# Layer 2's first gate row and its partner computed side by side and copied out unscaled; layer 1's MLP with last groups of two and six rows

### Which function is being tuned?

```python
# layer 1, second half: squared-relu MLP, 1024 -> 4096 -> 1024, and a layer norm
x = layer_norm(ALPHA * x + squared_relu_mlp(x, w_ff1[l], w_ff2[l]), ln2_g[l], ln2_b[l])

# layer 2, first half: 16 meta tokens put in front, rms norm, input product, gate
n = rms_norm(h, mix_norm_g)
z = n @ w_in.astype(h.dtype)
a, gate, c_q, c_kv, k_r = jnp.split(z, [...], axis=-1)
u = a * jax.nn.sigmoid(gate)
u = causal_depthwise_conv(u, conv_w, conv_b)      # 31 taps
```

### Which lines change?

In layer 1 the groups have four rows six times, then two (rows 24 and 25), then six (rows 26 to 31). The half-by-half last group therefore has six rows, and its weights are read twice, which adds two weight tiles. Three, two and two steps of the filling stand at the stages of the norm instead of two, one and one. The scratch areas of the second norm move to other memory.

```diff
-    NORM2 = (2, 1, 1)
+    NORM2 = (3, 2, 2)
...
+    def rows_of(self, g):
+        return range(4 * g, 4 * g + 4) if g < 6 else range(24, 26) if g == 6 else range(26, 32)
+
     def pe_project(self, t, g, half=None):
-        ks = range(4 * g, 4 * g + 4)
+        ks = self.rows_of(g)
```

```diff
+    def pe_first(self, t):
+        k, x2_ready, products = self.k, self.ffn.x2_ready, []
+        for name, col in (("gate", 512), ("a", 0)):
+            ...
+            p, before = k.claim((name, 0), 3, 348)
+            ...
+        for p, tile in products:
+            for c in range(8):
+                t.wait_ge(x2_ready, c + 1)
+                step(p, tile, 0, c)
+        for c in range(8):
+            t.wait_ge(x2_ready, 8 + c + 1)
+            for p, tile in products:
+                step(p, tile, 1, c)
+                ins = step(p, tile, 2, c)
+                if c == 7:
+                    k.close(t, ins, p, True)
+        self.pe_ones(t, ("rms",), self.total, self.ffn.x2_total, 14, self.rms_sum)
...
-        for c in range(2):
-            self.pe_gate(t, c)
+        self.pe_first(t)
+        k.label(("a", 0))
+        self.pe_gate(t, 1)
...
     def act_gate(self, a, c):
         p = self.k.products["gate", c]
         self.k.cast(a, p.tiles)
         if c == 0:
+            for name, out in (("gate", self.sig), ("a", self.u_pad[:, 0, CONV2 - 1:])):
+                p = self.k.products[name, 0]
+                a.wait_ge(*p.done)
+                a.copy(thirds_of(out), self.k.view(p), inc=p)
             self.act_root(a, ("rms",), self.rms, 1, D)
-        a.wait_ge(*p.freed)
+            a.wait_ge(self.gate_scaled, 1)
+        else:
+            a.wait_ge(*p.freed)
         a.act(self.sig, self.sig, ACT.Sigmoid, inc=self.gate_sig)
...
     def dve_gate(self, v, c, branch):
         k = self.k
         p = k.products["gate", c]
-        v.wait_ge(*p.done)
         if c == 0:
             self.dve_root(v, ("rms",), self.rms, self.M[2], 1, D)
-        v.settle()
-        v.tt(thirds_of(self.sig), k.view(p), thirds_of(self.rms), ALU.mult, inc=p)
+            v.wait_ge(*p.freed)
+            v.tt(self.sig, self.sig, self.rms, ALU.mult, inc=self.gate_scaled)
+        else:
+            v.wait_ge(*p.done)
+            v.settle()
+            v.tt(thirds_of(self.sig), k.view(p), thirds_of(self.rms), ALU.mult, inc=p)
...
-        p = k.products["a", c]
-        v.wait_ge(*p.done)
-        v.tt(thirds_of(self.u_pad[:, c, CONV2 - 1:]), k.view(p), thirds_of(self.sig), ALU.mult, inc=p)
+        p, u = k.products["a", c], self.u_pad[:, c, CONV2 - 1:]
+        if c == 0:
+            v.wait_ge(*p.freed)
+            v.tt(u, u, self.sig, ALU.mult)
+        else:
+            v.wait_ge(*p.done)
+            v.tt(thirds_of(u), k.view(p), thirds_of(self.sig), ALU.mult, inc=p)
```

More of the change, by code:

```diff
@@ L34 @@
 N_BLOCKS = (
-    8 * (1 + 4 * 4 + 4) + 2 * 8 * 8 + 2 * 8 * 32 + 2 * 8 * 4
+    8 * (1 + 4 * 4 + 4) + 2 * 8 * 8 + 2 * 8 * 32 + 2 * 8 * 5
     + 8 * 14 + 4 * 2 * 2 + 8 * 3 + 8 * 8 + 3 * 8 * 22
@@ L905, in __init__ @@
         self.mean, self.root, self.root_tmp, *self.squares = halves(1, 4) + halves(1, 5) + halves(0, 4)
-        own = [h for part in range(2) for slot in (2, 3) for h in halves(part, slot)]
-        self.mean2, self.root2, self.root_tmp2, self.squares2, self.part2 = own[0], own[1], own[2], own[3:6], own[6:8]
+        self.mean2, self.root2, *self.part2 = [self.tmp[:, i, 512 * j:512 * j + 512] for i in range(2) for j in range(2)]
+        *self.squares2, self.root_tmp2 = [core.x_plain[:, 1, c, META + 512:META + S] for c in range(4)]
         self.x_again = [s(f"x_landed{i}") for i in range(4)]
@@ L1048, in act_products @@
             if j >= 6:
-                a.wait_ge(*k.products["ff2", (j - 6) // 4, 7, None].done)
+                group = next(g for g in range(8) if j - 6 in self.rows_of(g))
+                a.wait_ge(*k.products["ff2", group, 7, None].done)
             a.copy(h, r, inc=self.h_rounded)
@@ L1086, in act @@
         a.wait_ge(*k.products["ff1", FF1 - 1, None].done)
+        a.wait_ge(self.h_ready, self.h_done(FF1 - 1))
         for c in range(8):
@@ L1260, in __init__ @@
         self.rope_landed, self.rms_sum, self.rms_guess = s("rope_landed"), s("rms_sum"), s("rms_guess")
-        self.gate_sig = s("gate_sigmoid")
+        self.gate_sig, self.gate_scaled = s("gate_sigmoid"), s("gate_scaled")
         self.row_square, self.row_total = s("latent_square"), s("latent_total")
@@ L1427, in pe_gate, with step @@
         self.pe_in(t, ("gate", c), 512 + c * P)
-        if c == 0:
-            self.pe_ones(t, ("rms",), self.total, self.ffn.x2_total, 14, self.rms_sum)
         self.pe_in(t, ("a", c), c * P)
+    def pe_first(self, t):
+        k, x2_ready, products = self.k, self.ffn.x2_ready, []
+        for name, col in (("gate", 512), ("a", 0)):
+            tile, at = divmod(len(k.blocks), BLOCKS)
+            assert at == 0
+            k.blocks += [block_of("w_in_2", c, col) for c in range(8)]
+            p, before = k.claim((name, 0), 3, 348)
+            for stream, value in before:
+                t.wait_ge(stream, value)
+            products.append((p, tile))
+        def step(p, tile, i, c):
+            t.wait_ge(k.w_ready, 4 * tile + c // 2 + 1)
+            t0, m = THREE[i]
+            w = k.w_hi[tile % 3][:, c, :], k.w_lo[tile % 3][:, c, :]
+            return k.three(t, k.ps[:, p.first + i, 0:m], w, (k.hi(c)[:, t0:t0 + m], k.lo(c)[:, t0:t0 + m]), c == 0, c == 7)
+        for p, tile in products:
[10 more added lines that the diff above has]
+        self.pe_ones(t, ("rms",), self.total, self.ffn.x2_total, 14, self.rms_sum)
     def pe_ring(self, t, freed=None):
```

### Where does the old version spend its time?

One profiled execution on the slowest core, in us unless ns is written; L12 is line 12 of the kernel. 1 busy time (PEld: TensorE's weight loads), 2 busy tenths in 40 slices (PEclk: granted clock), 3 DMA queues, 4 the chain that ended last, 5 costly groups with the idle time before them and its releaser, 6 DMA issues.

```text
span 3878.7 us, 39260 instructions
## 1 busy us (share of the span) xinstructions
PE 3551.8 (92%) x16326; PEld 2841.7 (73%) x16326; DVE 1759.1 (45%) x1812; ACT 1117.7 (29%) x1421; POOL 1064.8 (27%) x1136
## 2 busy tenths in 40 slices
PE   8988889999999689999999999999878999999697
PEld 6655667888887488555588998998766777777576
DVE  3566553222223678576455544544644223344413
ACT  3333242111111522334531111111324222332332
POOL 4111343232233133000023433443322211221053
PEclk9999999999999799899899999999989999999599
DMA  3000211111111211000111111111120110000132
GB/s 115 22 27 22 98 55 60 49 46 48 49 49 51 73 47 39 11 6 6 50 44 39 44 49 44 50 44 50 38 88 27 66 60 33 33 33 28 49 133 96
DMA packets 55897, 191.17 MB, mean 49 GB/s; under 512 B 6804, under 2 KB 7188, under 8 KB 55208
## 3 DMA queue, kind: packets, MB, share of 16 engines
q1 hardware_dynamic: 55720, 188.66, 13.7%
HBM read 171.78 MB, written 16.86 MB: 49 GB/s over the span
## 4 chain that ended last, share of the span: by engine, by line
PE 80%; DVE 12%; ACT 5%; issue 2%; DMA 1%; SPq 0%; DVEq 0%; ACTq 0%; POOL 0%; POOLq 0%
PE psum L263 21%; PE psum L265 21%; PE psum L264 21%; PE psum L136 14%; DVE work L96 2%; DVE res L96 2%; DVE res L105 1%; DVE mix L105 1%; ACT L124 1%; ACT res L124 1%; PE psum L296 1%; ACT work L124 1%; DVE work L114 1%; DVE u_padded L96 1%; PE psum L134 1%
## 5 line engine op out<-in xcount | busy, mean ns | idle before, releaser
L96 POOL TENSOR_TENSOR w_lo<-w_raw,w_hi 128x256 fp32r<-128x256 f32 x1132 | 1064.6, 971 | 2778.9 <-ACT w_hi L129 2778.9
L263 PE MATMUL psum<-x_hi,w_hi 128*128 128x512 f32 (+2 forms) x3448 | 1305.7, 379 | 84.9 <-DVE x_lo L96 31.8
L264 PE MATMUL psum<-x_lo,w_hi 128*128 128x512 f32 (+2 forms) x3448 | 1253.9, 364 | 0.0
L265 PE MATMUL psum<-x_hi,w_lo 128*128 128x512 f32 (+2 forms) x3448 | 1251.5, 363 | 0.0
L263 PEld LDWEIGHTS psum<-x_hi,w_hi 128*128 128x128 f32 x3448 | 658.2, 191 | 207.6 <-issue 67.7
L129 ACT CAST w_hi<-w_raw 128x1024 fp32r<-128x1024 f32 x283 | 296.3, 1049 | 1699.8 <-PE psum L265 1669.7
L264 PEld LDWEIGHTS psum<-x_lo,w_hi 128*128 128x128 f32 x3448 | 659.1, 191 | 96.8 <-issue 21.3
L265 PEld LDWEIGHTS psum<-x_hi,w_lo 128*128 128x128 f32 x3448 | 656.6, 190 | 84.3
L263 PE MATMUL psum<-h_hi,w_hi 128*128 128x512 f32 x864 | 345.3, 400 | 32.9 <-issue 10.4
L265 PE MATMUL psum<-h_hi,w_lo 128*128 128x512 f32 x864 | 342.9, 397 | 0.0
L264 PE MATMUL psum<-h_lo,w_hi 128*128 128x512 f32 x864 | 340.5, 394 | 0.0
(11 more groups left out here) (248 smaller groups left out, 3400.8 us busy)
## 6 DMA issues: line engine op xcount, KB each, us to landing
w_raw<-w_dram SPq DMA_DIRECT2D x283, 512.0 KB, 3.2
res<-spill SPq DMA_DIRECT2D x4, 1044.0 KB, 8.8
res<-x_dram SPq DMA_DIRECT2D x8, 512.0 KB, 9.5
res<-x_dram SPq DMA_DIRECT2D x4, 1024.0 KB, 8.0
spill<-res SPq DMA_DIRECT2D x1, 4096.0 KB, 12.1
spill_a<-mix SPq DMA_DIRECT2D x8, 512.0 KB, 2.6
res<-spill_a SPq DMA_DIRECT2D x4, 1024.0 KB, 7.9
x_plain<-spill SPq DMA_DIRECT2D x4, 1024.0 KB, 11.4
```

Of the source, the lines that this page charges most:

```text
L96: self.mark(self.e.tensor_tensor(out, a, b, op), inc)
L263: t.e.matmul(out, whi, xhi, start=k == 0, stop=False, skip_group_check=True)
L264: t.e.matmul(out, whi, xlo, start=False, stop=False, skip_group_check=True)
L265: ins = t.e.matmul(out, wlo, xhi, start=False, stop=last_k, skip_group_check=True)
```

### What were the times without the change?

| what | value |
|---|---|
| median of three runs | 3878.3 us (3875.3 to 3882.01) |
| profiled execution, its own time | 3880.52 us |
| its span in the trace | 3878.7 us |
| PE busy | 3551.8 us, 92% of the span, 16326 matmuls |
| DVE busy | 1759.1 us, 45% |
| ACT busy | 1117.7 us, 29% |
| POOL busy | 1064.8 us, 27% |
| mean granted TensorE clock | 0.948 |
| chain that ended last | PE 80%, DVE 12%, ACT 5%, issue 2%, DMA 1% |

### What happened to the run time?

About level: a run takes 0.4% less time than it did.

The changed kernel took 3861.5 us (median of five runs, 3860.78 to 3866.91) against 3878.3 us before. The ratio is 0.996, with a 95% interval of 0.9947 to 0.9972: 16.8 us less, about half of the 33 us that were forecast, and 2.5 us above the upper end of the range.

A forecast was written before the change was run, and what follows sets the result against it. The prediction took TensorE to be short of work, held up by the norm's chain of VectorE and ScalarE operations. Layer 1's 11 us plus layer 2's head's 22 us made 33 us less, so 3845 us, range 3833 to 3859.

The forecast's parts named there:

- The step that failed: Half 0's norm in layer 1: VectorE sets its length with unchanged work, so 48 matmuls filling under it count 11 us.
- the worst case: Both places: half-clock chunks, a stretched norm, banks held by taps and starved filling eat all 33 us and 12 more, 3890 us.
- layer 1's 11 us: Layer 1's second norm: regrouped MLP rows let half 0's sum start 48 matmuls earlier, about 11 us.
- The second term: Layer 2's head, gate row and partner: TensorE about 27 us ahead, VectorE the later of the two, so 22 us counted.
- The winning back: Layer 2's head, after the first write of u: VectorE regains waits that TensorE ended, some 8 us in all.

### Why was the prediction wrong?

The forecast was 3845 us, within 3833 to 3859; measured were 3861.5 us. The kernel became faster as forecast, but by 16.8 us and not by 33. A lead below is how much earlier an instruction of VectorE starts in the trace of after than in that of before, less the 1.98 us that lie ahead of everything the change touches. A filling step is three matmuls of the work for half 1 that are dealt out between the steps of half 0's norm.

**The main cause of the gain** is layer 2's head. With the gate row and its partner side by side and copied out by ScalarE, and nothing else changed, the kernel took 3862.0 us instead of 3878.2 us. TensorE's wait of 10.18 us for the partner's banks was gone, and the chunks of half 1 kept it busy. Which part of this the side-by-side order brings and which the copies is open, as they were not run apart. The new groups of layer 1 alone gave 3876.6 us, 1.7 us less and inside the noise.

**The step that failed** is the one on layer 1: that VectorE sets the length of half 0's norm, and so all 11 us of matmuls moved under it count. That holds for the second part of the norm, where the rows are scaled and rounded. It doesn't hold for the first part, in which eight squares are summed by TensorE: in the kernel before, TensorE was busy 17.39 of 19.4 us there and VectorE 9.19 us. The forecast had read the second part's rows alone (TensorE busy 7.9 of 25 us). In the first part the filling stands in the same queue ahead of each square, so it is itself the pace: with two steps ahead of each square instead of one, squares that waited for nothing came every 2.26 us instead of every 1.56 us, and with seven steps instead of four ahead of the first square that one came 2.0 us later. The part took 24.7 us instead of 19.4 us. That is 5.3 us given back. With the old numbers of steps put back ahead of the squares, and three steps instead of two at each row of the second part, the first part took 18.0 us and the kernel 3854.8 us, with the same work on every engine. The forecast had named this stretching, but only as a part of the worst case, and gave it no price in the sum.

A smaller loss was not thought of. Half 0's norm began 8.8 us and not 11 us earlier. A group of two rows makes short products, and the first few came while VectorE was still at the last hidden row; TensorE waited 1.98 us for a bank. Behind the wait it did 9 matmuls in 3.6 us, at a granted clock of 0.58. In a second execution the wait was as long and the clock stayed at 1.00 (15 matmuls in 3.6 us), and half 0's norm began 10.3 us earlier; so 1.5 us of this loss are the clock's. In the kernel after, the timeline of PE shows the wait:

```profile
1172.46 0.50 PE L263 MATMUL psum<-h_hi,w_hi 128*128 128x512 f32 x1 [1.98 <-DVE res L105]
```

Of layer 1's 11 us, 3.1 us reached half 1's norm.

**The second term, on layer 2's head, was right in its first half and too large in the second.** It said that VectorE follows the root and writes `u`, the gated product, 14 us earlier, and that it wins back another 8 us by waits that TensorE no longer causes. The lead at the first conv tap was 17.4 us, 3.1 of them from layer 1, so the head's part made 14.3 us. The chunks were not slowed by a low clock either: 14.30 of 14.30 us busy at 1.00. The winning back went nearly as forecast in size up to the key rotation, where the lead was 23.9 us, 20.8 without layer 1's, so 6.5 of the 8 us. But the one wait that the forecast named, 3.45 us at a later eviction, was not among those won: it became 3.79 us. Behind the rotation 3.9 us were lost again: at the attention the lead was 20.0 us, 16.9 by this term, not 22. At the rotation VectorE, which was late by its taps, held the banks of the rotated keys. TensorE waited 7.14 us, where it had waited 2.21 us before the change, and then went at half clock: in the busy time by stretch of the kernel after,

```profile
core 0: us, PE busy (x) PEld busy (x) DVE busy (x) ACT busy (x) POOL busy (x), PEclk, DMA share, GB/s
1415.00:1419.00 4.00, 0.00 (x0) 0.00 (x0) 3.80 (x4) 1.50 (x2) 1.70 (x2) 0.54 0.32 100
1419.00:1426.00 7.00, 6.57 (x24) 6.57 (x25) 6.72 (x7) 0.00 (x0) 0.00 (x0) 0.53 0.04 18
1426.00:1434.00 8.00, 8.00 (x52) 8.00 (x51) 5.82 (x6) 0.00 (x0) 0.00 (x0) 1.00 0.00 0
```

it did 24 matmuls in 7 us, against 52 in the 8 us behind them. Moving five taps behind the key latents' norm cut the wait to 2.20 us and put the start of the attention 5.8 us further ahead; 4.9 us of that stood at the rotation already, and behind it 3.0 us were lost all the same. The forecast's count of waits to win back took VectorE alone and left out the wait that its lateness makes on TensorE. How much of the 3.9 us that wait costs is not shown: with a wait as long (7.11 us) a second execution of the changed kernel lost 1.5 us there, and so did the kernel with the head's part alone (7.13 us). Of the 2.4 us between the two executions, some 1.3 go with the clock right behind the wait, which stayed low for 20 matmuls in the first and for 10 in the second, at 0.13 us more for each. So the head's part is worth 17 to 19 us at the attention, by these three traces.

**The last part of the difference** lies behind the change. At the attention the kernel was 20.0 us ahead, and the medians are 16.8 us apart. The remaining 3 us are not settled: two executions of the changed kernel differed by 12.4 us in the attention and by 8.0 us in total, with equal instructions and a granted clock of 0.93 and 0.89 there; whether the chip or the execution makes this difference is open. The Trainium skill, TensorE: Matmul & The Clock Gate, section "What's actually happening", says that the clock gate's activity window runs freely and isn't reset when a kernel starts, so that one kernel may measure differently from run to run. The traces agree in so far as the same wait of 1.98 us was followed by a clock of 0.58 in one execution and of 1.00 in the other; none of these runs shows the window itself.

By the first execution's trace, the two losses where the change acts, about 8 us in layer 1 (11 - 3.1) and about 5 us at the head (22 - 16.9), and these 3 us, make up the 16 us between the forecast and the measurement.

### What carries over to other kernels?

Filling that is put into an engine's queue ahead of a step which others depend on is free only while that step would have waited for something else anyway. Read how far apart those steps start: if they wait for nothing, the filling already sets their pace, and more of it belongs behind them. Look at each part of a stage by itself before work is moved into it; here the hole was in the second part and most of the new filling went into the first. Where VectorE becomes late by work put between its evictions, look for the next product that needs the banks it holds. And compare two executions of one kernel at the same instruction before a difference of a few microseconds is given to an edit.

### What did the runs show of the hardware?

- The clock fell in a 7.14 us pause of TensorE, and behind it matmuls of 348 columns came 0.29 us apart instead of 0.16 us, the levels of 1.2 and 2.4 GHz.
- Pauses of one length had both outcomes. Behind a pause of 1.98 us the same kernel went on at 0.58 of full clock over 3.6 us in one execution and at 1.00 in another. At the key rotation the clock fell behind a pause of 2.20 us in the kernel with five taps moved (first line, soon after the pause), and stayed up behind one of 2.21 us in the kernel before (second line; the granted clock is the third number from the right):

```profile
1414.80:1418.20 3.40, 3.40 (x13) 3.40 (x13) 3.22 (x4) 1.07 (x1) 0.00 (x0) 0.50 0.41 154
```

```profile
1445.30:1448.70 3.40, 3.40 (x21) 3.40 (x22) 3.33 (x3) 2.00 (x2) 0.10 (x1) 1.00 0.47 154
```

- VectorE's operations on two SBUF inputs are slower beside GpSimd's. In the kernel after, two lines of the timeline of DVE, the first while GpSimd was idle, the second while it was busy (from 1297.29 us, 4.51 us long):

```profile
1294.09 0.74 DVE L105 SCALAR_TENSOR_TENSOR x_lo<-res,vectors,x_hi 128x512 fp32r<-128x512 f32 x1
...
1301.14 1.21 DVE L105 SCALAR_TENSOR_TENSOR x_lo<-res,vectors,x_hi 128x512 fp32r<-128x512 f32 x1
```

  The Trainium skill, SBUF — State Buffer, section "SBUF: two separate sides", says that VectorE and GpSimd share one pair of ports, taken by one instruction at a time, and that a VectorE operation with two SBUF inputs meets a GpSimd operation there that reads SBUF. The trace agrees in direction, with 1.21 us against 0.74 us for the same operation.
- A float32 sum of 512 columns against ones costs TensorE more than its filling neighbours: at 2.26 us per square, 1.40 us are the six filling matmuls and 0.86 us the square.
